# One of attention's six ada chunks weighed on VectorE, and the first mixing matmuls moved into the end of attention

**Profiler page.** The page is one execution under the profiler, slowest core; times in us unless marked ns, Lnnn a source line. Parts: engine busy times, 40 slices in busy tenths (PEclk is TensorE's granted clock), DMA queues, the critical chain, the costliest instruction groups (busy, mean ns, idle before and its releaser), DMA issues.

```text
span 710.5 us, 11245 instructions
## 1 busy us (share of the span) xinstructions
PE 656.4 (92%) x4579; PEld 343.5 (48%) x4579; DVE 313.5 (44%) x679; ACT 163.3 (23%) x337; POOL 50.0 (7%) x104
## 2 busy tenths in 40 slices
PE   3999999999989979999996899999999799999974
PEld 2565555557755644333332644455655533333342
DVE  3317768366537754222111636920668542311126
ACT  4112000254432231111111430140122311111123
POOL 2000000000000001121113000000000011111130
PEclk9999999999999989999999999999999799999997
DMA  9999263869994467999996893633952689999852
GB/s 315 362 408 377 100 265 120 347 257 431 416 424 159 167 264 286 344 412 415 422 429 236 318 407 143 236 142 155 382 210 101 284 309 343 406 421 420 370 171 89
DMA packets 38533, 210.75 MB, mean 297 GB/s; under 512 B 4849, under 2 KB 15889, under 8 KB 23120
## 3 DMA queue, kind: packets, MB, share of 16 engines
q1 hardware_dynamic: 27792, 182.07, 64.1%
q0 software_dynamic: 7376, 21.24, 8.0%
q10 hardware_dynamic: 3312, 6.70, 2.5%
HBM read 198.57 MB, written 17.45 MB: 304 GB/s over the span
## 4 chain that ended last, share of the span: by engine, by line
PE 74%; DVE 12%; DMA 8%; issue 3%; ACT 2%; SPq 1%; DVEq 0%; POOLq 0%; POOL 0%; ACTq 0%
PE bank L1741 20%; PE bank L2082 15%; PE bank L2096 9%; PE bank L2178 4%; PE bank L1768 4%; DVE work L1031 3%; DVE work L1028 2%; PE bank L1986 2%; PE bank L1809 2%; DMA work<-h_all,table 2%; DMA ring<-in_ada_w 2%; DVE xT L1031 2%; DMA y_slots<-work,y_row 2%; PE bank L2155 1%; PE bank L2050 1%
## 5 line engine op out<-in xcount | busy, mean ns | idle before, releaser
L1741 PE MATMUL bank<-state,ring 128*128 128x384 f32 x320 | 104.8, 487 | 0.0
L2082 PE MATMUL bank<-ring,work 128*32 128x512 f32 x896 | 100.9, 594 | 0.0
L1741 PE MATMUL bank<-work,ring 128*128 128x384 f32 x256 | 83.9, 488 | 0.3 <-DVE work L1028 0.3
L1741 PEld LDWEIGHTS bank<-state,ring 128*128 128x128 f32 x320 | 60.2, 190 | 41.0 <-issue 0.8
L1741 PEld LDWEIGHTS bank<-work,ring 128*128 128x128 f32 x256 | 48.2, 190 | 34.4 <-DVE work L1028 1.4
L2082 PEld LDWEIGHTS bank<-ring,work 128*32 128x32 f32 x896 | 28.0, 110 | 60.4 <-issue 60.0
L1511 DVE COPY work<-bank 128x512 f32<-128x512 f32 x16 | 11.1, 691 | 104.6 <-PE bank L2056 104.6
L2096 PE MATMUL bank<-ring,work 128*32 128x512 f32 x448 | 51.0, 595 | 2.2 <-ACT work L902 2.2
L1031 DVE SCALAR_TENSOR_TENSOR work<-ring,csil,work 128x768 f32<-128x768 f32 x56 | 52.5, 1009 | 0.0
L653 POOL DMA_INDIRECT work<-h_all,table x16 | 16.9, 1056 | 433.0 <-PE bank L1986 350.7
L2178 PE MATMUL bank<-ring,state 128*128 128x512 f32 x96 | 43.5, 613 | 2.4 <-ACT state L778 2.4
(11 more groups left out here) (257 smaller groups left out, 813.2 us busy)
## 6 DMA issues: line engine op xcount, KB each, us to landing
ring<-in_moe SPq DMA_DIRECT2D x72, 1024.0 KB, 11.4
ring<-in_ada_w SPq DMA_DIRECT2D x10, 3072.0 KB, 14.9
work<-in_moe SPq DMA_DIRECT2D x12, 1024.0 KB, 10.1
state<-in_moe SPq DMA_DIRECT2D x12, 1024.0 KB, 10.4
ring<-in_ada_w SPq DMA_DIRECT2D x9, 1024.0 KB, 12.2
work<-in_ada_w SPq DMA_DIRECT2D x3, 3072.0 KB, 13.8
ring<-in_gm_in SPq DMA_DIRECT2D x4, 2048.0 KB, 7.9
ring<-in_ev_in SPq DMA_DIRECT2D x2, 3072.0 KB, 14.6
```

The lines of the kernel that those rows point to most:

```text
L1741: mm = pe.matmul(ps[:, 0:T], w[:, k, j * P:j * P + P], x[:, k, :], start=(k == 0), stop=(k == KD - 1))
L2082: mm = pe.matmul(moe_bank(l, p % 2)[rows, :], h_slotT[:, p % 2, k * P + BLOCK * n:k * P + BLOCK * n + BLOCK], held(place_of(e))[:, k * 512 ...
```

**Starting point.**

| what | value |
| --- | --- |
| median of 3 runs | 713.2 us (712.74 to 716.03) |
| profiled execution, its own time | 712.29 us |
| span of the profiled execution | 710.5 us |
| TensorE busy | 656.4 us, 92% of the span |
| VectorE busy | 313.5 us, 44% of the span |
| line 1741, mixing, both layers: 256 records for 128 matmuls | 83.9 us busy |
| lines 1634 and 1638, a weighed row on TensorE, in the chain | 0.57 and 0.22 us |
| lines 1652 and 1684, a full row on TensorE, in the chain | 1.88 and 0.87 us |
| DMA share, 161.6 to 196.1 us | 1.00, at 422 GB/s |
| granted TensorE clock, 198 to 200, 200 to 201.5, 201.5 to 203, 203 to 204.7 us | 1.00, 0.88, 0.50, 0.54 |
| granted TensorE clock, 260.3 to 262, 262 to 264, 264 to 266, 266 to 268 us | 0.50, 0.50, 0.50, 1.00 |
| line 1986, two groups of 24 records, at 261.91 and 267.35 us | 4.86 and 2.92 us |

**Reference program.**

```python
for l in range(DEPTH):                                # DEPTH = 2; layer 0 is even, layer 1 odd
    mp = split(silu(c_ctx) @ w_ada[l] + b_ada[l], 6)  # "ada": w_ada[l] is 1024 x 6144
    ms = split(silu(c) @ w_ada[l] + b_ada[l], 6)
    hp = modulate(rmsnorm(xp, g_mix[l]), mp[0], mp[1])
    hs = modulate(rmsnorm(xs, g_mix[l]), ms[0], ms[1])
    # even layer: projection "ev_in", gated conv, 8-head latent attention, output projection "mix_out"
    op, os_ = even_mixer(hp, ...), even_mixer(hs, ...)  # out = concat([y_conv, attn], -1) @ w_out
    xp, xs = xp + mp[2] * op, xs + ms[2] * os_
    hp = modulate(rmsnorm(xp, g_ffn[l]), mp[3], mp[4])  # hs likewise
    xp, xs = xp + mp[5] * moe(hp, ...), xs + ms[5] * moe(hs, ...)
```

**Change tried.** Chunk 5 joins WEIGHED, and chunks 5 and 6 change places in the ring: 5 takes the slot of chunk 3, and 6 the slot of the third ev_in chunk. VectorE weighs the eight tiles of chunk 5 between its other work: two tiles after `ada(4)`, three ahead of the q_up heads, one after heads 3 and 7 each, and the last one behind the k_up copies. TensorE makes row 5 from the weighed sums. Of the first mixing tile (d = 0) the matmuls k = 0 to 3, which read the convolution's output, are issued in the last two steps of attention, three in step 8 and one in step 9.

```diff
@@ -57,7 +57,7 @@
 ADA_COLS = 768
 ADA_TILES = ADA_COLS // P
 EARLY = 2
-WEIGHED = (3, 4, 11, 13, 14, 15)
+WEIGHED = (3, 4, 5, 11, 13, 14, 15)
 LATE_WEIGHED = 13
 HALF_TILES = 3 * KD
 EV_TILES = 18
@@ -80,6 +80,8 @@
         kind, i = key
         place = i[1] % HELD if kind == "moe" else 0
         s = SPARE if kind == "ada" and i in (11, 12, 15) else place if place >= SLOTS else (r + place) % SLOTS
+        if key in (("ada", 5), ("ada", 6)):
+            s = (r + 1 if i == 5 else r - 1) % SLOTS
         home[key] = s, turns[s]
         turns[s] += 1
         before[key], last[s] = last.get(s), key
@@ -1191,6 +1193,8 @@
                 take(tt(mixT[:, j, TP:T], conv_t[:, TP + 3:U - 1], ps[:, TP:T], ALU.mult), "ev_in", 14 + j)
                 if j == 2:
                     ada(4)
+                    weigh(5, range(2))
+            weigh(5, range(2, 5))
             for h in range(HEADS):
                 ps = product("q_up", h)
                 tt(qT[NOPE:QK, h, :], ps[NOPE:QK, 0:T], rope[NOPE:QK, :], ALU.mult)
@@ -1200,10 +1204,13 @@
                 take(tt(rope_t[NOPE:QK, :], ps[QK:P, 0:T], rope[QK:P, :], ALU.mult), "q_up", h)
                 wait_taken("q_up", h)
                 tt(qT[NOPE:QK, h, :], qT[NOPE:QK, h, :], rope_t[NOPE:QK, :], ALU.add).then_inc(s_qrope, 1)
+                if h % 4 == 3:
+                    weigh(5, range(5 + h // 4, 6 + h // 4))
             for j in range(HEADS // 2):
                 ps = product("k_up", j)
                 dve.wait_ge(s_even_key, j + 1)
                 take(dve.tensor_copy(kT[0:NOPE, 2 * j + 1, :], ps[NOPE:P, :]), "k_up", j)
+            weigh(5, range(7, KD))
 
 
             def maxima(h):
@@ -1732,14 +1739,15 @@
                 pe.wait_ge(s_hs, NORMED.index(q) * KD + k + 1)
                 pe.wait_ge(s_hp, NORMED.index(q) * KD + k + 1)
 
-            def transposed(key, w, j, x, ready=None):
+            def transposed(key, w, j, x, ready=None, tiles=range(KD)):
 
                 ps = opened(*key)
-                for k in range(KD):
+                for k in tiles:
                     if ready is not None:
                         ready(k)
                     mm = pe.matmul(ps[:, 0:T], w[:, k, j * P:j * P + P], x[:, k, :], start=(k == 0), stop=(k == KD - 1))
-                closed(mm, *key)
+                if KD - 1 in tiles:
+                    closed(mm, *key)
 
 
             pe.wait_ge(s_ones, 5)
@@ -1865,10 +1873,18 @@
                         mm = half(c, 1 + kt, slice(TP, T), slice(P + kt * TS, P + (kt + 1) * TS), kt == 0, kt == 2)
                 closed(mm, "attend", pair)
 
+            def first_mixed(tiles):
+
+                transposed(("mix_out", 0, 0), weights(("ev_out", 0), 512), 0, mixT, lambda k: emptied(("ev_in", 14 + k)), tiles)
+
             for s in range(HEADS + 2):
                 if s < HEADS:
                     score(s)
                 ada(attention_ada(s)[1], attention_ada(s)[0])
+                if s == HEADS:
+                    first_mixed(range(3))
+                if s == HEADS + 1:
+                    first_mixed(range(3, 4))
                 if 1 <= s <= HEADS:
                     turn(s - 1)
                 if s >= 3 and s % 2:
@@ -1876,13 +1892,7 @@
 
             def mixed(l):
 
-                def even(k):
-                    if k < 4:
-                        emptied(("ev_in", 14 + k))
-                    else:
-                        emptied(("attend", k - 4))
-
-                return even if l == 0 else lambda k: pe.wait_ge(s_sg, k + 1)
+                return (lambda k: emptied(("attend", k - 4))) if l == 0 else lambda k: pe.wait_ge(s_sg, k + 1)
 
             def shift(l):
 
@@ -1899,7 +1909,7 @@
                     if d == SHIFT_AFTER + 1:
                         shift(l)
                     transposed(("mix_out", l, d), weights(("ev_out" if l == 0 else "gm_out", d // 4), 512), d % 4, mixT,
-                               mixed(l) if d == 0 else None)
+                               mixed(l) if d == 0 else None, range(4 if l == 0 and d == 0 else 0, KD))
                     if d == HEAD_ROW_AFTER:
                         ada_rows(HEAD_ADA[l])
 
```

**Predicted.** The prediction took TensorE to bound the whole stretch from ev_in to mixing, with few pauses. Its terms +1.7 +2.0 -3.9 +1.5 summed to +1.3 us, so 714.5 us, with a range of 710.5 to 717.5 us.

**After the run.** Change in run time: +0.75%.

The changed kernel took 719.85 us (median of 8 runs, 715.68 to 722.87), against 713.79 us for the kernel before beside it (712.74 to 716.05). The ratio is 1.0075, with a 95% interval of 1.0043 to 1.0107: slower, by some 5 to 6 us. The profiled execution took 722.87 us with a span of 721.1 us. It is the longest of the eight, so not all of its 10.6 us over the profiled execution of before belong to the change; which do is read stage by stage.

A forecast was written before the change was run, and what follows sets the result against it.

The forecast's parts named there:

- The first head comes later by 1.7 us: Start of attention: VectorE's last weighing, two operations of 0.94 us, stands between key copies and maxima, adding 1.7 us.
- The pause that the short row 5 leaves lowers the clock: Start of attention: TensorE idles about 3.5 us behind the shortened row 5 and the clock falls, charged at 2.0 us.
- At the end of attention 3.9 us are won: End of attention: mixing matmuls fill two TensorE pauses and keep the clock up, winning about 3.9 us.
- 2.6 us of matmuls moved: End of attention: four matmuls of 0.65 us go into the pauses, taking 2.6 us out of the mixing.
- less 0.4: End of attention: the moved matmuls overfill the pauses of 1.78 and 0.92 us by some 0.4 us.
- 1.5 for the attend: End of attention: with the clock kept up, the attend takes 1.7 us instead of 3.22 at half clock.
- Chunk 11 comes some 6 us late, and routing covers all but 1.5 us: Load queue to routing: row 6 frees chunk 9's slot some 6 us later, delaying chunk 11's weighing; 1.5 us remain.
- the first two terms: Start of attention: the first head's later softmax, +1.7 us, and TensorE's idling with the lowered clock, +2.0 us.
- the fourth: Load queue to routing: chunk 11 lands some 6 us later, routing covers a few microseconds, and +1.5 us remain.

**Why the prediction was wrong.**

The main cause of the slowdown is the new order of the slots: chunk 9's load waits for row 6 instead of row 5, in a stretch where the DMA queue had been full (shares 0.98 and 0.97 before, 0.09 and 0.02 after, from 164 to 172 us). Chunk 11, further back in the queue, comes 8 us late, VectorE weighs it late, and TensorE waits 2.46 us behind the mixing and then runs at a lower clock. With chunk 5's and 6's slots changed over alone, the kernel took 716.25 us, 0.38% more than before (0.17 to 0.59). With the weighing of chunk 5 ended before the key copies, the slots by themselves decide between 718.33 us (new order) and 712.76 us (put right), and the latter can't be told from before (ratio 1.0011, 0.9979 to 1.0043). With the slots put right and nothing else, the changed kernel took 715.27 us instead of 719.85; there the intervals of the two ratios overlap.

The prediction was 714.5 us, 1.3 us above before, from four terms: +1.7, +2.0, -3.9 and +1.5 us. In this pair of traces the four come to +5.0 us at the routing. Point by point:

- **The first head comes later by 1.7 us, since the last weighing of chunk 5, two operations, stands ahead of its maxima.** Right: 1.68 us.
- **The pause that the short row 5 leaves lowers the clock, 2.0 us.** Right in kind, 2.54 us in size: the second head's transposes were 4.22 us late, the first's 1.68. The clock was granted at 0.50 from 164 to 168 us. The size is a matter of the execution: behind an equal pause of 3.40 us the low clock cost 1.6 us in the trace with the slots put right and 4.0 us in the one without the moved matmuls (0.8 us of later start taken off). With the weighing ended early the pause was 2.08 us and the clock held at 1.00.
- **At the end of attention 3.9 us are won.** 3.55 us in this pair of traces (4.22 us late at the second head, 0.67 us late in the mixing). The prediction's own parts, 2.6 us of matmuls moved, less 0.4, and 1.5 for the attend, come to 3.7 and not to 3.9. And the 1.5 us was an attend at half clock in the one trace of before, so that the term came near was in part luck: with the same pauses of 1.78 and 0.92 us, in the kernel with the slots alone changed over, the attend took 1.73 us instead of 3.22. Set against that trace, the moved matmuls win 2.1 us (the mixing's third tile done at 218.85 us, 1.0 us of later start taken off, against 216.77 with the moved matmuls alone). Of the time nothing was seen: with the moved matmuls alone the kernel took 713.63 us, a ratio of 1.0006 (0.9980 to 1.0032). So this term was sized too large. In that kernel's one trace 4.2 us were won up to the second layer's gather, and two groups at a lower clock in the second layer's experts and behind them gave back 1.7 us each, behind pauses no longer than those of before.
- **Chunk 11 comes some 6 us late, and routing covers all but 1.5 us.** This is the step that failed, and it was sized too small. Between the mixing and the routing the changed kernel lost 4.3 us (from 0.67 to 5.0 us late). The delay was 8.05 us, not 6. The slots alone make it 3.7 us, and the rest comes from the late first head and the low clock, which push row 6, and with it chunk 9's load, to 171 us (with the first head on time the delay was 3.8): the first two terms fed the fourth, and the sum took them as independent. The cover was there, but it is TensorE's row 11 that uses it up, since that row needs the whole weighing: before, the weighing was done 4.9 us ahead of it. With 8.05 us of delay row 11 began 3.2 us late, 2.5 of them on top of the mixing's own 0.67, and behind the pause of 2.46 us a group of 12 transpose records took 2.82 instead of 1.53 us. That loss of 1.3 us to the clock stood in no term.

The interplay shows in pairs of runs. With the first head on time but the queue late the kernel took 718.33 us (ratio 1.0099); with the queue right too, 712.76. Mending attention's start alone won nothing that can be measured in the time, though in its trace row 11 began 4.2 us sooner than in the changed kernel, still behind a wait of 1.28 us for VectorE. The queue's part fits what the Trainium skill states on the page "DMA: Bandwidth & Descriptors", section "Two DMAs through the same engine are not ordered": within one queue of a DMA engine, descriptors start in order. This trace agrees: chunk 11, issued at 208.01 us, was weighed from 226.65 on, 18.6 us later (13.8 before), the DMA share being 0.93 or more until 224.

What stays open: the sum of the stages up to the first gather does not give the time of every run. With the weighing early the first gather was only 0.5 us late, and yet the time was 0.99% longer, in four runs; with the slots put right as well it was 3.1 us early, and the time was that of before. Single executions differ by some microseconds in the experts' stages, which the change doesn't touch: in the changed kernel's trace the first gather took 9.67 us and cost 2.6 us more of waiting, where in no other run the wait for the first gather was more than some 0.4 us longer than before. The last large group of TensorE's matmuls took 5.40 us in four of the eight traces and 7.0 to 7.1 us in the other four, behind pauses of 2.33 to 2.43 us in all of them. The whole time goes with the clock as well: among one kernel's executions the slower ones are by and large those with the lower mean granted clock (the changed kernel's fastest took 715.68 us at 0.976 and its slowest 722.87 us at 0.967; the fastest of 24 of the kernel before took 710.24 us at 0.978 and the slowest 717.30 us at 0.971). Averaged over its executions the clock was 0.975 before, 0.973 with the moved matmuls alone and 0.971 in the changed kernel. Whether a kernel's own pauses make the low clock likelier, or chance does, was not tested.

**What to carry to other kernels.**

When a change moves a buffer's slot, follow the whole load queue and not the moved load alone: each load waits for its slot's last user. Here the queue had been full, and 7.6 us of standing still arrived as 8.05 us at the last consumer, some 55 us later and on another engine. Terms that push the same release are to be added before they are compared with a cover, and the cover is the shortest wait of all the consumers, TensorE's included. And a stage that runs at half clock in one trace is not a sure gain for a change that fills the pause ahead of it.

**What the runs showed of the hardware.**

Pauses of 1.78 and 0.92 us, with seven transposes between, were followed by half clock in the trace of before (granted 0.50, an attend of 3.22 us) and by full clock in two other runs (1.73 us each: the slots alone, and the changed kernel without moved matmuls). A pause of 2.08 us left the clock at 1.00 in two runs, and one of 2.46 us was followed by a mean of 0.75 over 252 to 256 us. Pauses of 2.33 to 2.43 us ahead of the last large group of matmuls were followed by full clock in four traces (5.40 us) and by a lower one in four (7.0 to 7.1 us, granted 0.76 or 0.77). Behind a pause of 3.40 us the granted clock was down to 0.50 in all three traces that have it, for unequal stretches. The changed kernel and the one without the moved matmuls run the same program up to the last two steps of attention, and yet the first 64 records of row 6 behind that pause took 2.27 us in the first and 3.64 us in the second; with the slots put right the first seven transposes still ran at full speed (0.99 us), and the clock fell only then. So equal pauses do not settle the clock.

The Trainium skill states of the stretch at low speed at a kernel's start, on the page "TensorE: Matmul & The Clock Gate", Part 1, that the same kernel spends a different number of matmuls at the low clock from one run to the next. These traces agree in kind, in the middle of a kernel: 2.27 against 3.64 us for the same 64 records.
